# A layer entry on unnormalised rows, with most of its projections on split operands

### Which function is being tuned?

```python
# T = 256 tokens + 16 meta tokens = 272, D = 1024, INNER = 2048, 16 heads
def _rms_norm(x, g):
    return x * rsqrt(mean(x * x, -1) + 1e-6) * g

h = h + _rms_norm(m, norm_post[0])             # m: the RWKV layer's output
u = _rms_norm(h, norm_pre[1])
c_q, c_kv, k_rope, g = split(u @ w_in, [512, 768, 832])      # 512, 256, 64, 2048 wide
q = _rms_norm(c_q, q_norm) @ w_q_up            # 16 x (128 + 64 rotary)
kv = _rms_norm(c_kv, kv_norm) @ w_kv_up        # 16 x (128 keys + 128 values)
k_rope = _rope(k_rope, pos)                    # shared by the heads
o = causal_attention(q, [k_nope, k_rope], v)
m2 = (o * silu(g)) @ w_out
out = (h + _rms_norm(m2, norm_post[1]))[16:]
```

### What was edited?

The sum becomes `h*sd + m*gain`, where `sd` is the root of `m`'s norm: the rows are `sd` times too large, and the next norm's epsilon is scaled by `sd` squared. These rows, times the layer's gain and without their own norm's factor, feed the projections. c_kv's two outputs stay plain, but share a loop over the channel tiles with the sums of squares; the other five outputs and the values use split operands. The factors are folded into c_kv's and c_q's own norms, and the missing one (`rs`) is put on the rotary key and on each head's gate. c_q is now 256 tokens wide instead of 272. The tanh of a gate reads the scaled copy. The transposed tokens for the end are divided by `sd`. GpSimd now makes the low parts of the even units, VectorE those of the odd ones. Nine more weight units are split.

```diff
@@ -46,7 +46,7 @@
...
-    order += outs("mla_w_in_2", MLA_CKV, range(2), DT)
+    order += [tile("mla_w_in_2", k, m, MLA_CKV) for k in range(DT) for m in range(2)]
...
+        assert taken[0] <= W_HI_RW
...
+        eps_sd, mean_v, eps_v, root_v, mean_k, root_k, fac_k, mean_q, root_q, fac_q = [area(AT_OM + i * T2, T2) for i in range(10)]
+        vg = u
...
+        mla_block = head_block - (DT + 4 * DT + 4 * UB)
+        unit_start += list(range(mla_block, NBLOCKS, UB))
+        head_unit = rw_end + (head_block - mla_block) // UB
...
+                return whole, w_hi_rw[:, i % HALVES, :], ring_lo[:, at:at + UB * P], unit_start[i] // CB
...
@@ -1274,25 +1278,52 @@
...
-            norm(DT, T2)
+            pair_banks = [free_bank(), free_bank()]
+            for k in range(DT):
+                pe.wait_ge(S("hg_ready"), 2 * DT + k + 1)
+                for b in pair_banks:
+                    ins = nc.tensor.matmul(b[:, 0:T2], weights(), vg[:, k, :], start=k == 0, stop=k == DT - 1)
+                    if k == DT - 1:
+                        ins.then_inc(S("proj_done"), 1)
+                if k >= 2:
+                    sum_tile(k - 2, DT, T2)
+            for t in range(DT - 2, DT):
+                sum_tile(t, DT, T2)
+            project_split(vg_hi, vg_lo, DT, "mla_lo", T=T2)
+            raw = pn[0]
+            pe.wait_ge(S("lat_ready"), 1)
+            norm(2, T2)
+            for m in range(4):
+                project_split(vg_hi[:, :, META:], vg_lo[:, :, META:], DT)
+                if m == 0:
+                    pe.wait_ge(S("proj_taken"), raw)
+                    nc.tensor.matmul(bank[3][:, 0:T2], C("perm"), kr[:, 0, :], start=True, stop=True).then_inc(S("swapped"), 1)
+            pe.wait_ge(S("mla_lo"), DT + 2)
+            for g in range(4):
+                i = unit_at[blk[0]]
+                blk[0] += UB
+                pe.wait_ge(S(("w_lo_even", "w_lo_odd")[i % 2]), i // 2 + 1)
+                for a, n in RCH:
+                    b = free_bank()
+                    for k in range(2):
+                        w_hi, w_lo = [x[:, 512 * k:512 * k + 512] for x in unit(i)[1:3]]
+                        c_hi, c_lo = ckvn_hi[:, k, a:a + n], ckvn_lo[:, k, a:a + n]
+                        nc.tensor.matmul(b[0:n, :], c_hi, w_hi, start=k == 0, stop=False)
+                        nc.tensor.matmul(b[0:n, :], c_lo, w_hi, start=False, stop=False)
+                        ins = nc.tensor.matmul(b[0:n, :], c_hi, w_lo, start=False, stop=k == 1)
+                    ins.then_inc(S("proj_done"), 1)
+                if g == 0:
+                    pe.wait_ge(S("lat_ready"), 2)
+                    norm(4, T1, 2)
+            pe.wait_ge(S("kr_ready"), 1)
             for t in range(2):
+                span = slice(META + t * P, META + (t + 1) * P)
+                nc.tensor.transpose(bank[3][:, t * P:(t + 1) * P], sd[:, span], C("ident"))
                 for k in range(DT):
-                    ins = nc.tensor.transpose(bank[4 + 2 * t + k // 4][:, k % 4 * P:k % 4 * P + P],
-                                              h[:, k, META + t * P:META + (t + 1) * P], C("ident"))
+                    ins = nc.tensor.transpose(bank[4 + 2 * t + k // 4][:, k % 4 * P:k % 4 * P + P], h[:, k, span], C("ident"))
             ins.then_inc(S("swapped"), 1)
-            u2 = lambda k: u[:, k, :]
-            for m in range(2 + 1):
-                project(u2, DT, T2, None if m else "u_tile", 2 * DT)
-            norm(2, T2)
-            for _m in range(4):
-                project(u2, DT, T2)
-            nc.tensor.matmul(bank[3][:, 0:T2], C("perm"), kr[:, 0, :], start=True, stop=True).then_inc(S("kr_swapped"), 1)
-            pe.wait_ge(S("lat_ready"), 2)
-            for g in range(4):
-                project_tokens(lambda k: ckvn[:, k, :], 2, RCH)
-                if g == 0:
-                    norm(4, T2, 2)
...
             def project_gate():
-                project_split(u2_hi, u2_lo, DT)
+                project_split(vg_hi[:, :, META:], vg_lo[:, :, META:], DT)
...
+            def split_ahead():
+                split_hi(units_ahead(int(starts[taken_n[0] + 1 + parts_done[0]])))
             for b, t in enumerate(OUT_ENDS + [5, 6, 7]):
+                if b == 6:
+                    split_hi(rw_end + HALVES)
                 take_and_square(mo[:, t, :], b, out_bank(t), scale=V("norm_post_2", t))
             norm_root(T2, D)
-            norm_of_h(3 * DT, T2)
+            for t in range(0, DT, 2):
+                act.wait_ge(S("h_tile"), 3 * DT + t + 2)
+                for i in (t, t + 1):
+                    nc.scalar.activation(vg[:, i, :], h[:, i, :], ACT.Copy, scale=V("norm_pre_2", 8 + i)).then_inc(S("hg_ready"), 1)
+                for i in (t, t + 1):
+                    norm_square(h[:, i, :], i, T2)
+            for t in range(DT):
+                act.wait_ge(S("hg_ready"), 2 * DT + t + 1)
+                nc.scalar.activation(vg_hi[:, t, :], vg[:, t, :], ACT.Copy).then_inc(S("mla_hi"), 1)
             for b in range(2):
                 take_and_square(ckv[:, b, :], b)
+            def root_of(n, out, mean):
+                act.wait_ge(S("lat_ready"), n)
+                nc.scalar.activation(out, mean, ACT.Sqrt).then_inc(S("norm_sd"), 1)
+            root_of(1, root_v, mean_v)
+            split_ahead()
             take(kr[:, 0, :], n=T2)
-            norm_root(T2, 256)
+            root_of(2, root_k, mean_k)
             for b in range(4):
-                take_and_square(cq[:, b, :], 2 + b)
+                split_ahead()
+                take_and_square(cq[:, b, :], 2 + b, T=T1)
+                if b == 1:
+                    for t in range(2):
+                        act.wait_ge(S("cq_ready"), t + 1)
+                        nc.scalar.activation(ckvn_hi[:, t, :], ckvn[:, t, :], ACT.Copy).then_inc(S("mla_hi"), 1)
+            act.wait_ge(S("rw_zeroed"), 4)
             for g in range(4):
-                if g == 0:
-                    act.wait_ge(S("rw_zeroed"), 4)
                 for t, (_, n) in enumerate(RCH):
+                    split_ahead()
                     take(vt[0:n, t, g * 512:(g + 1) * 512], rows_=slice(0, n), n=512)
                 if g == 0:
-                    act.wait_ge(S("lat_ready"), 2)
-                    norm_root(T2, 512)
-                    split_hi(rw_end + 1)
-                    for t in range(2):
-                        nc.scalar.activation(ckvn_hi[:, t, :], ckvn[:, t, :], ACT.Copy).then_inc(S("mla_hi"), 1)
+                    root_of(3, root_q[:, 0:T1], mean_q[:, 0:T1])
                 if g == 1:
                     for t in range(4):
-                        act.wait_ge(S("cq_ready"), t + 1)
-                        nc.scalar.activation(cqn_hi[:, t, :], cqn[:, t, META:], ACT.Copy).then_inc(S("mla_hi"), 1)
-                if g == 2:
-                    for t in range(DT):
-                        nc.scalar.activation(u2_hi[:, t, :], u[:, t, META:], ACT.Copy).then_inc(S("mla_hi"), 1)
-                    split_hi(rw_end + HALVES)
-            def split_ahead():
-                split_hi(head_units(int(starts[taken_n[0] + 1 + parts_done[0]])))
+                        act.wait_ge(S("cq_ready"), 2 + t + 1)
+                        nc.scalar.activation(cqn_hi[:, t, :], cqn[:, t, :], ACT.Copy).then_inc(S("mla_hi"), 1)
...
-                nc.scalar.activation(hin[:, hd % 2, 2, 0:T1], bank[i % 2][:, 0:T1], ACT.Copy)
+                nc.scalar.activation(hin[:, hd % 2, 2, 0:T1], bank[i % 2][:, 0:T1], ACT.Copy).then_inc(S("proj_taken"), 1)
+            def tanh_gate(hd):
+                act.wait_ge(S("at_scaled"), hd + 1)
                 if hd >= 1:
                     act.wait_ge(S("at_gated"), hd)
-                nc.scalar.activation(atanh, bank[i % 2][:, 0:T1], ACT.Tanh, scale=0.5).then_inc(S("proj_taken"), 1)
+                nc.scalar.activation(atanh, hin[:, hd % 2, 2, 0:T1], ACT.Tanh, scale=0.5).then_inc(S("at_tanh"), 1)
...
+            odds = [rw_end // 2]
+            def split_odd(upto):
+                while 2 * odds[0] + 1 < min(upto, len(unit_start)):
+                    split_lo(dve, V_, 2 * odds[0] + 1, "w_lo_odd")
+                    odds[0] += 1
+            def next_root():
+                norm_n[0] += 1
+                dve.wait_ge(S("norm_sd"), norm_n[0])
+            def lower_rows(lo_, full, hi, n):
+                dve.wait_ge(S("mla_hi"), n)
+                V_.tensor_tensor(lo_, full, hi.bitcast(F32), ALU.subtract).then_inc(S("mla_lo"), 1)
+            split_odd(rw_end + 2)
+            next_root()
             dve.wait_ge(S("proj_taken"), n1)
             for t in range(0, DT, 2):
                 two = slice(t, t + 2)
-                link(V_.tensor_tensor(mo[:, two, :], mo[:, two, :], over(rs[:, :], 2), ALU.mult))
+                link(V_.tensor_tensor(h[:, two, :], h[:, two, :], over(sd[:, :], 2), ALU.mult))
                 V_.tensor_tensor(h[:, two, :], h[:, two, :], mo[:, two, :], ALU.add).then_inc(S("h_tile"), 2)
```

(147 more changed lines are left out.)

1 line of the change is left out of this document (removed).

### Where does the old version spend its time?

The page is one execution under the profiler, slowest core; times in us unless marked ns, Lnnn a source line. Parts: engine busy times, 40 slices in busy tenths (PEclk is TensorE's granted clock), DMA queues, the critical chain, the costliest instruction groups (busy, mean ns, idle before and its releaser), DMA issues.

```text
span 1574.9 us, 26577 instructions
## 1 busy us (share of the span) xinstructions
PE 1513.6 (96%) x10458; PEld 1323.5 (84%) x10458; DVE 959.2 (61%) x1833; ACT 829.1 (53%) x2027; POOL 108.5 (7%) x52
## 2 busy tenths in 40 slices
PE   7999899999999999898899999999999998999997
PEld 7698777887889999797788898888888886489986
DVE  3367477444348885687777777777777203455653
ACT  3164544454247775555666666666665311455553
POOL 1143000000000000000000000000000000022233
PEclk9999999999999999999999999999999999999999
DMA  9364223212345555332111111111101224333331
GB/s 369 125 213 149 102 81 107 81 54 75 130 149 185 185 187 188 107 108 81 55 55 55 55 33 49 55 55 55 55 28 55 72 93 197 107 107 111 132 115 47
DMA packets 25820, 167.75 MB, mean 107 GB/s; under 512 B 3680, under 2 KB 5088, under 8 KB 6112
## 3 DMA queue, kind: packets, MB, share of 16 engines
q1 hardware_dynamic: 24512, 164.93, 29.9%
q10 hardware_dynamic: 1184, 1.11, 0.2%
HBM read 164.99 MB, written 1.05 MB: 105 GB/s over the span
## 4 chain that ended last, share of the span: by engine, by line
PE 86%; DVE 7%; ACT 5%; issue 2%; DMA 1%; DVEq 0%; SPq 0%; ACTq 0%
PE bank L743 7%; PE bank L744 7%; PE bank L745 7%; PE bank L727 7%; PE bank L1086 4%; PE bank L1069 4%; PE bank L874 3%; PE bank L820 3%; PE bank L757 3%; PE bank L1236 3%; PE bank L1220 3%; PE bank L1099 3%; PE bank L1071 2%; PE bank L1070 2%; PE bank L766 1%
## 5 line engine op out<-in xcount | busy, mean ns | idle before, releaser
L1471 ACT ACTIVATE w_hi<-ring 128x1024 fp32r<-128x1024 f32 x146 | 153.6, 1055 | 64.3 <-PE bank L745 43.5
L656 DVE TENSOR_TENSOR w_lo<-ring,w_hi 128x1024 fp32r<-128x1024 f32 x80 | 100.4, 1258 | 84.2 <-ACT w_hi L1471 83.3
L1439 ACT ACTIVATE arena<-bank 128x272 f32<-128x272 f32 (+2 forms) x165 | 66.9, 407 | 136.3 <-PE bank L745 40.2
L1069 PE MATMUL bank<-x_hi,w_hi_rw 128*128 128x272 f32 x384 | 135.3, 352 | 0.1
L743 PE MATMUL bank<-u_hi,w_hi 128*128 128x256 f32 x448 | 129.7, 289 | 1.4 <-DVE w_lo L656 1.4
L744 PE MATMUL bank<-u_lo,w_hi 128*128 128x256 f32 x448 | 126.4, 282 | 0.0
L1071 PE MATMUL bank<-x_hi,ring_lo 128*128 128x272 f32 x384 | 110.9, 289 | 0.0
L1070 PE MATMUL bank<-x_lo,w_hi_rw 128*128 128x272 f32 x384 | 110.7, 288 | 0.0
L745 PE MATMUL bank<-u_hi,w_lo 128*128 128x256 f32 x320 | 90.5, 283 | 0.0
L743 PE MATMUL bank<-in_hi,w_hi 128*128 128x256 f32 x288 | 82.0, 285 | 5.8 <-ACT arena L1439 5.3
L743 PEld LDWEIGHTS bank<-u_hi,w_hi 128*128 128x128 f32 x448 | 85.5, 191 | 2.0 <-issue 1.5
(11 more groups left out here) (468 smaller groups left out, 4247.2 us busy)
## 6 DMA issues: line engine op xcount, KB each, us to landing
ring<-wstream SPq DMA_DIRECT2D x151, 1024.0 KB, 4.9
con<-consts SPq DMA_DIRECT2D x1, 2400.0 KB, 15.2
h<-xT SPq DMA_DIRECT2D x1, 1024.0 KB, 6.2
arena<-wlora ACTq DMA_DIRECT2D x1, 1024.0 KB, 4.8
out<-arena SPq DMA_DIRECT2D x4, 256.0 KB, 2.5
arena<-decays SPq DMA_DIRECT2D x2, 384.0 KB, 5.4
gain_post<-gains SPq DMA_DIRECT2D x1, 512.0 KB, 5.9
arena<-decays SPq DMA_DIRECT2D x1, 256.0 KB, 5.6
```

Of the source, the lines that this page charges most:

```text
L656: ops.tensor_tensor(lo, whole, hi.bitcast(F32), ALU.subtract).then_inc(S(signal), 1)
L1069: nc.tensor.matmul(b[:, 0:T2], w_hi, x_hi[:, x, k, :], start=k == 0, stop=False)
L1439: nc.scalar.activation(out, bank[i % 2][rows_, 0:n], func, **kw).then_inc(S("proj_taken"), 1)
L1471: nc.scalar.activation(hi, whole, ACT.Copy).then_inc(S("w_hi_ready"), 1)
```

### What were the times without the change?

| | before |
|---|---|
| time, median of 3 | 1575.47 us (1575.0 to 1579.58) |
| profiled execution | 1576.71 us, span 1574.9 us |
| PE busy | 1513.6 us, 96% |
| DVE busy | 959.2 us, 61% |
| ACT busy | 829.1 us, 53% |
| POOL busy | 108.5 us, 7% |
| chain that ended last | PE 86%, DVE 7%, ACT 5%, issue 2%, DMA 1% |

### What happened to the run time?

About level: a run takes 0.21% less time than it did.

The kernel takes 1573.34 us (median; 1572.57 to 1575.72) against 1577.13 us of the kernel before, timed again beside it. The ratio is 0.9979, with a 95% interval from 0.9970 to 0.9988: faster, by 0.0021 x 1577 = 3.3 us (3.8 by the two medians), where 15.5 us were forecast. It lies 7 us outside the range, and within 0.3% of the kernel before, an outcome that was given a chance of 0.04.

What follows compares the result with a forecast made beforehand. TensorE was taken to bound the kernel. Savings of 5.5, 4.1 and 7.8 us sum to 17.4; against them stood one to three microseconds of new waits and a slow start, giving 1560.0 us, 8 times in 10 between 1556.0 and 1566.0.

Steps and rivals of the forecast that it cites:

- The entry: From the first norm's root to the heads' first split product: three parts save 5.5, 4.1 and 7.8, together 17.4 us.
- One multiply more per head stays hidden, since VectorE is busy 14.85 of 22 us.: In the attention heads: VectorE's extra multiply per head, about 0.4 us, costs no time.
- The size of that multiply, put at 0.4 us.: In the attention heads: VectorE's one added multiply takes about 0.4 us per head.
- The rival named beforehand: Heads: scaled gate and later tanh lengthen each output's way 1.3 us, 21 us for 16; near 1579; slower had 0.02.
- The entry's first part: rows 2.6 us behind the root of the norm.: Entry, before the projections: first rows exist after 2.6 us, where plain outputs began after 13.9; saves about 5.5 us.
- The two paired outputs and the sums, 2 x 3.67 + 3.7 = 11.0 us by the terms of the sum.: Entry, first projections: a plain output costs 3.67 us, and the eight sums stay as 3.7 us of work.
- A slow start: Entry, first outputs: named without its own size, beside one to three microseconds of new waits for high and low parts.
- The five split outputs, put at 4.1 us saved.: Entry, four c_q outputs and rotary key: split takes about 2.8 or 2.95 us each against 3.67; saves about 4.1.
- The values, put at 3.9 us a group.: Entry, values: 18 split products per group take 3.9 us against 5.45; stretch falls from 25.1 to 17.3, saving 7.8.
- waits for late splitting: Entry, first value to heads' first product, kernel before: 5 of the 25.1 us are waits for splitting done late.

### Why was the prediction wrong?

The direction was right and the size was not: 15.5 us were forecast, 3.3 came. There are two main causes. The entry, from the last product of `m` to the first split product of the heads, won 9.4 us instead of 17.4 (67.55 to 58.16 us). And the factor `rs`, put on the gates instead, then took 6.1 us back in the attention loop (seven pairs of heads in 133.16 us instead of 127.04; 5.3 us in two other runs of the same loop). The second is shown outright: with that factor left out, each tanh back in its place and all else kept, a pair of heads takes 18.16 us, as before the change (18.15), against 18.97 with it, and the kernel takes 1568.1 us instead of 1573.3.

- **"One multiply more per head stays hidden, since VectorE is busy 14.85 of 22 us."** This is the step that failed most. A busy share says nothing of a place in a chain. A pair became 0.82 us longer, by two waits of TensorE. One multiply stands between the two heads' maxima, and the probabilities come about 0.33 us later. The other makes ScalarE's tanh wait, and the next rotary query, which TensorE's swap needs, stands behind that tanh in ScalarE's order. Moving only the tanh behind the query made the pair 18.49 us and the kernel 1570.0 us, with VectorE as busy as before; the 0.33 us that are left between 18.49 and 18.16 go with the multiplies. No run moved a multiply out of the way of the probabilities: one that put it behind the second head's maximum left it ahead of them, where TensorE waited 0.67 us as before, and made a new wait, with pairs of 19.35 us.
- **The size of that multiply, put at 0.4 us.** It takes 2.54 us where it matters, as it starts 0.15 us behind a GpSimd split of 2.41 us and ends 0.28 us after it. The Trainium skill, page "SBUF — State Buffer", section "SBUF: two separate sides", says that VectorE and GpSimd share a pair of ports under an exclusive lock held for a whole instruction, which also a VectorE operation with two inputs in SBUF takes against a GpSimd operation that reads there; this multiply and this split are such a pair. By that rule the later one stands still until the other ends; this trace agrees. The kernel before shows the same: its gate operation took 2.29 us beside GpSimd. Nothing of TensorE's order waited for it there. What the multiply would cost in a place away from the split was not measured.
- **The rival named beforehand** (the scaled gate and the later tanh lengthen the way to each head's output by 1.3 us, and the kernel ends near 1579) had the right two operations, at a third of the price (0.41 us a head), and another path: TensorE waited for the probabilities and for the next rotary query, not for a head's output.
- **The entry's first part: rows 2.6 us behind the root of the norm.** Nearly right (2.9 us), but the root itself came 3.0 us later than before, which the sum had no term for. ScalarE was given the high parts of three weight units ahead of the last outputs of the layer before, and two of them were still on their way. With those two moved behind the rows, the root came on time, the entry fell from 58.2 to 56.2 us and the kernel to 1569.8 us. With the third moved as well, VectorE met GpSimd's splits twice (its low parts of the rows took 7.08 us instead of 2.91, the norm of the latents c_kv 3.06 instead of 0.91), and the entry was again 58.6 us. So the wait was real and also easily traded for another.
- **The two paired outputs and the sums, 2 x 3.67 + 3.7 = 11.0 us by the terms of the sum.** They took 12.7. The first twelve records took 4.79 us, and 2.99 us in a run where the granted clock was 1.00 there; it was 0.62 of full over those 4.8 us here. "A slow start" was among the few microseconds set aside for waits, without a size.
- **The five split outputs, put at 4.1 us saved.** Right: rotary key, latents and the sums and swap between them take 15.9 us, where the sum left 15.8 (27.3 us before for all seven outputs with these, less 7.3 for the plain pair and 4.1).
- **The values, put at 3.9 us a group.** Too low. Products of 512 columns follow each other at 0.233 us, not 0.217, so 72 of them are 16.8 us; with the c_q sums of 1.7 and about 2 us at the changes of group and of row tile the stretch is 20.5 us instead of 17.3. The kernel before was also misread there: of its 25.1 us, 5 were called waits for late splitting, but its trace has one wait of TensorE in them, of 1.76 us, for an output that ScalarE took late behind its splits. That wait did go. The 5 us stood in no sum.

Added up for the entry: 3.0 for the root, 0.3 for the rows, 1.6 for the first products, 0.1 for the outputs, 3.2 for the values, less 0.2 for the transposes: 8.0 us, which are the 17.4 - 9.4 = 8.0 that are missing. These are the terms of one profile. In three runs that share the entry's code it took 58.1, 59.4 and 60.0 us, with the root 4.7 to 5.1 us behind the last product instead of 4.3. What remains open is why the granted clock falls ahead of the first products at another moment, or not at all, in runs with the same work (2.99 to 5.78 us for the same twelve records), and whether the 0.33 us at the maxima can be had.

With the wait for the root and the wait ahead of the swap removed by order alone (high parts of two units later, the tanh behind the query), the kernel takes 1566.5 us, 0.9939 of the kernel before.

### What carries over to other kernels?

A factor that is taken off one critical path can land on another. Before counting it as hidden, find the instruction that follows it in each engine's own order, and who waits for that one; the engine's busy share doesn't answer this. Work that an engine is given early, while its data may still be on the way, holds up all that stands behind it: place it by when the data lands, and look what runs beside GpSimd once it moves.

### What did the runs show of the hardware?

A VectorE operation that reads SBUF alone and starts while a GpSimd subtraction of 2.4 us runs ends after it, whatever its own length; so did all 99 of them in the eight profiles of this case, while 14 of 22 that read a PSUM bank as well ended ahead of it. For instance, 0.42 became 2.54 us, two scalings of 0.57 together became 2.77 us, and eight low parts of 2.91 us together became 7.08 us with two GpSimd operations beside them. It goes by the order of the starts: where a VectorE split of 1.22 us began 0.01 us ahead of GpSimd's, it kept its length, and GpSimd's took 3.47 us instead of 2.41.

What the lower clock costs behind waits of about 3 us differs by up to 2.8 us: the first twelve records took 2.99, 4.39, 4.79, 5.24 and 5.78 us in runs whose code up to there differs at most by ScalarE's and VectorE's order. Two of them show why: with the granted clock at 0.50 from 1310.4 to 1317.2, products that began at 1313.6 took 4.79 us, and with the same level from 1308.2 to 1315.0, products that began at 1309.1 took 5.78. At the lower level three split products of 256 columns step 0.64 us, at the full one 0.35. The Trainium skill, page "TensorE: Matmul & The Clock Gate", Part 1, says that the gate's traced levels are half and full, 1.2 and 2.4 GHz, and never one between. The 0.50 and 1.00 of these stretches agree, and the 0.62 is then a mean over both. By these frequencies 768 columns are 0.64 us and 0.32 us, an estimate from that page; the first is what the trace shows, and at the full clock it has 0.03 us more.
